# A row for the running sum in the key stage of gated linear attention, with the gate product one tile ahead

## The chip, the cores and the metric

One Trainium2 chip, eight cores, one launch. Each core runs the same program on its own input: the sequence up to and including its own 128 tokens, padded with zeros in front. The metric is the device time in microseconds (us) of the slowest core.

## The reference, cut to what matters

A decoder block: gated linear attention (GLA) beside RWKV-7, merged by gates, then an MLP. This case touches only the state that GLA carries from the earlier tokens into a core's own 128.

```python
h = _rmsnorm(x, norm_mix)                        # (1024 tokens, 1024)
log_a = log_sigmoid(g_al @ gla_a_w2 + gla_a_b) / 16   # one log decay per token and key channel (512)
# S_t = diag(alpha_t) S_{t-1} + k_t^T v_t
```

For a core's own tokens the state that comes in is the sum over earlier tokens s of k_s * exp(sum of log_a over the tokens after s) times v_s. The kernel computes the decayed keys k_dec of seven tiles of 128 earlier tokens, and from them GT = x^T k_dec, a 1024 by 512 matrix with which the state follows once the value weights are there.

## The kernel before, in words

The stage is `_gla_prefix` (the lines 226 to 415). It follows `_prepare`, which normalises and transposes x, and comes ahead of `_gla_own`. Each of these functions is a block of its own: the engines run their own instruction lists in it and meet at its end. GpSimd, VectorE, ScalarE, TensorE and SyncE are held together only by semaphores, and each runs its list in the order in which it is written.

The seven tiles (PREFIX = 7) are handled from the latest to the earliest, n = 0 to 6. For each:

- `gate(n)` on TensorE (L270): z = gate features times weights, 17 rows deep, 512 channels, plain float32. ScalarE then computes |z| (L326), exp(-|z|) (L328) and log(1 + ...) (L330), and VectorE min(z, 0) (L381) and la = min - log (L388), which is 16 times the log decay.
- `keys(n)` on TensorE (L278): 24 matmuls of 128x512, the key projection in three products of high and low parts.
- `sums(n)` on TensorE (L286, L287): R = ones^T after + later^T la. The matrix `later` is 1 where row i > column j, so that the second product sums the decays of the later tokens of the same tile; `after` holds, row by row, the sum of la over the tiles handled before, and the product with `ones` sums its rows and gives every token the total of all later tiles. Both are plain float32 and accumulate in one PSUM bank.
- GpSimd (L315) computes after(n) = after(n-1) + la(n-1).
- ScalarE: exp(R / 16) (L350); VectorE: times the keys (L394); then ScalarE rounds it to the high part (L339, `round_k`) and VectorE forms the low part (L375, `rest_of_k`), both one round later.

In round 0 VectorE also does the token shift of the two low-rank rates (L399, L401). In round 6 ScalarE waits for `keys(6)` to end, because the rounded x takes the room of the key weights: `round_x(0)` (L335) and `rest_of_x(0)` (L371). The product GT (L301) takes 21 matmuls for each of 8 blocks k and starts when x block 0 is split in two.

All buffers of a tile are double: the PSUM banks Z, K and R, and az, mz, la and decay. So TensorE's `keys(n)` waits for L394 of tile n-2, `gate(n)` for L381 and L326 of n-2, and `sums(n)` for L350 of n-2.

Of the kernel before, what the change touches and what calls it, by code (L numbers as in the profile page):

```python
# [9 lines left out]
ALU = mybir.AluOpType  # L10
ACT = mybir.ActivationFunctionType
# [7 lines left out]
HALF = 512  # L19
# [204 lines left out]
def _gla_prefix(nc, sems, d, x, hT_high, hT_low, w_k_high, w_k_low, raw_wa, raw_g, lora_wa, lora_g, gla_al, aw, GT, ring, cst):  # L224
# [3 lines left out]

    ones, later = cst["ones"], cst["later"]
    with ExitStack() as ctx:  # L230
        sb = lambda n, s=(P, HALF): ctx.enter_context(nc.sbuf_tensor(n, list(s), F32))
        az, mz, decay, la = ([GT[:, 2 * n + i, :] for i in range(2)] for n in range(4))
        after = [sb(f"g_after{i}") for i in range(2)]
        k_high, k_low = (ctx.enter_context(nc.sbuf_tensor(f"g_k_{n}", [P, PREFIX, HALF], F32R)) for n in ("high", "low"))
# [6 lines left out]
        bank = [ctx.enter_context(nc.psum_tensor(f"g_ps{i}", [P, HALF], F32)) for i in range(8)]  # L241
        pe_s = Steps(nc, sems, "g_pe", ["z", "k", "r"])
        act_s = Steps(nc, sems, "g_act", ["abs", "exp", "log", "decay"])
        dve_s = Steps(nc, sems, "g_dve", ["min", "la", "k_dec"])
        k_parts = {n: Steps(nc, sems, f"g_k_{n}", ["k"]) for n in ("high", "low")}
        x_parts = {n: Steps(nc, sems, f"g_x_{n}", [f"{k}" for k in range(KT)]) for n in ("high", "low")}
        pool_s = Steps(nc, sems, "g_pool", ["after"])
        gram = Steps(nc, sems, "g_gram", [f"{k}" for k in range(KT)])
# [14 lines left out]
        def _(pe):  # L263
            def gate(n):
                t = slice(tile(n) * P, (tile(n) + 1) * P)
                if n >= 2:
                    pe.wait_ge(dve_s.sem, dve_s.count("min", n - 2))
                if n >= 2:
                    pe.wait_ge(act_s.sem, act_s.count("abs", n - 2))
                pe.matmul(bank[Z[n % 2]][:], gla_al[:, t], aw[:], start=True, stop=True).then_inc(pe_s.step("z"), 1)  # L270

            def keys(n):
                t = slice(tile(n) * P, (tile(n) + 1) * P)
                if n >= 2:
                    pe.wait_ge(dve_s.sem, dve_s.count("k_dec", n - 2))
                for k in range(KT):
                    for i, (y, w) in enumerate(((hT_high, w_k_high), (hT_high, w_k_low), (hT_low, w_k_high))):
                        mm = pe.matmul(bank[K[n % 2]][:], y[:, k, t], w[:, k, :], start=k + i == 0, stop=k + i == KT + 1)  # L278
                mm.then_inc(pe_s.step("k"), 1)

            def sums(n):
                if n >= 2:
                    pe.wait_ge(act_s.sem, act_s.count("decay", n - 2))
                pe.wait_ge(pool_s.sem, pool_s.count("after", n))
                pe.wait_ge(dve_s.sem, dve_s.count("la", n))
                pe.matmul(bank[R[n % 2]][:], ones[:], after[n % 2][:], start=True, stop=False)  # L286
                pe.matmul(bank[R[n % 2]][:], later[:], la[n % 2][:], start=False, stop=True).then_inc(pe_s.step("r"), 1)  # L287
            for n in range(PREFIX):
                gate(n)
                keys(n)  # L290
                sums(n)
            for k in range(KT):

                if k == 2:
                    pe.wait_ge(dve_s.sem, dve_s.count("k_dec", PREFIX - 1))
                pe.wait_ge(x_parts["low"].sem, x_parts["low"].count(f"{k}"))
# [6 lines left out]

        @block.gpsimd
        def _(pool):
            nc.gpsimd.memset(after[0][:], 0.0).then_inc(pool_s.step("after"), 1)
            for n in range(1, PREFIX):
                if n >= 1:
                    pool.wait_ge(dve_s.sem, dve_s.count("la", n - 1))
                if n >= 1:  # L310
                    pool.wait_ge(pool_s.sem, pool_s.count("after", n - 1))
                if n >= 2:
                    if n >= 2:
                        pool.wait_ge(pe_s.sem, pe_s.count("r", n - 2))
                nc.gpsimd.tensor_tensor(after[n % 2][:], after[(n - 1) % 2][:], la[(n - 1) % 2][:], ALU.add).then_inc(pool_s.step("after"), 1)  # L315

        @block.scalar
        def _(act):
            A = nc.scalar.activation

            def gate(n):
                z = az[n % 2]
                act.wait_ge(pe_s.sem, pe_s.count("z", n))
                if n >= 2:
                    act.wait_ge(dve_s.sem, dve_s.count("la", n - 2))
# [11 lines left out]
            def round_k(n):  # L337
                act.wait_ge(dve_s.sem, dve_s.count("k_dec", n))
                A(k_high[:, n, :], decay[n % 2][:], ACT.Copy).then_inc(k_parts["high"].step("k"), 1)  # L339
            for n in range(PREFIX):  # L340
                gate(n)
                if n:
                    round_k(n - 1)
                if n == PREFIX - 1:
                    act.wait_ge(pe_s.sem, pe_s.count("k", n))
                    round_x(0)
                act.wait_ge(pe_s.sem, pe_s.count("r", n))
                if n >= 2:
                    act.wait_ge(k_parts["low"].sem, k_parts["low"].count("k", n - 2))
                A(decay[n % 2][:], bank[R[n % 2]][:], ACT.Exp, scale=1 / 16).then_inc(act_s.step("decay"), 1)  # L350
            round_k(PREFIX - 1)
# [14 lines left out]
        def _(dve):  # L366
# [9 lines left out]
            for n in range(PREFIX):  # L376
# [9 lines left out]
                if n >= 1:  # L386
                    dve.wait_ge(pool_s.sem, pool_s.count("after", n - 1))
                V.tensor_tensor(la[i][:], mz[i][:], az[i][:], ALU.subtract).then_inc(dve_s.step("la"), 1)  # L388
                if n:
                    rest_of_k(n - 1)  # L390
                if n == PREFIX - 1:
                    rest_of_x(0)
                dve.wait_ge(act_s.sem, act_s.count("decay", n))
                V.tensor_tensor(decay[i][:], bank[K[i]][:], decay[i][:], ALU.mult).then_inc(dve_s.step("k_dec"), 1)  # L394
                if n == PREFIX - 1:
# [1569 lines left out]
```

## Time and profile before

| | us |
|---|---|
| median of 3 runs | 994.05 |
| lowest, highest | 982.36, 1001.15 |
| the profiled execution, its time | 980.12 |
| its span on core 0, the slowest | 978.3 |
| spans of the eight cores | 966.7 to 978.3 |
| the stage, to the first matmul of GT, on core 0 | 55.0 to 115.5 |

The profiled execution is the one from which all rows are taken. It was 14 us below the median of the three timed runs. The span runs from the first to the last instruction of a core, and 1.8 us lie around it. An engine's busy time is the time in which it carries out instructions; the granted clock is the part of its full clock that TensorE had, on average, in a stretch.

### The profile page before, as it was taken

The page shows a single profiled execution, that of the slowest core. Times are in us where ns is not written, and L with a number is a line of the kernel's source. Part 1 is how long each engine was busy: PE and PEld are TensorE (multiplying, and loading weights), DVE is VectorE, ACT ScalarE, POOL GpSimd, SP SyncE. Part 2 cuts the span into 40 slices and gives each one's busy share as a digit, 9 for nine tenths or more (in the row PEclk, how much of TensorE's full clock was granted, in tenths as well). Part 3 has the DMA queues.
Part 4 walks back from the last instruction along what each step waited for, and adds up shares of the span by engine and source line. Part 5 has one row for each costly group of instructions (what it writes and reads, how often), then busy time and mean ns, then how long its engine had stood idle before and what let it go on. Part 6 is the DMA issues. An engine that isn't in the chain of part 4 may idle for free. (4 is left out here: it accounts for less than half of the span.)

```text
span 978.3 us, 36636 instructions; the slowest of 8 cores (966.7 to 978.3 us)
## 1 busy us (share of the span) xinstructions
PE 907.0 (93%) x16522; PEld 727.2 (74%) x16522; DVE 515.0 (53%) x1309; ACT 484.9 (50%) x1117; POOL 30.4 (3%) x36
## 2 busy tenths in 40 slices
PE   2999999998899999999989999999999899999996
PEld 2566688878789888888878888888888454457774
DVE  5523422105666575565676565866566222347864
ACT  7456711205365656545564555565546221146763
POOL 0012000001000000000000000000000000000000
PEclk9999999998999999999999999999999899999999
DMA  9100033631100011000020000100001478889991
GB/s 287 54 1 1 0 125 132 261 135 35 60 3 4 4 51 48 3 4 4 25 62 15 4 4 5 46 4 5 4 3 52 136 246 293 263 296 334 340 339 50
DMA packets 12782, 91.40 MB, mean 93 GB/s; under 512 B 2625, under 2 KB 4289, under 8 KB 8146
## 3 DMA queue, kind: packets, MB, share of 16 engines
q1 hardware_dynamic: 12626, 89.06, 26.9%
q8 instruction: 130, 2.13, 0.9%
q14 instruction: 26, 0.21, 0.1%
HBM read 88.53 MB, written 0.52 MB: 91 GB/s over the span
## 5 line engine op out<-in xcount | busy, mean ns | idle before, releaser
L841 PE MATMUL r_ps<-hT_high,r_w_parts 128*128 128x256 f32 x1024 | 233.8, 305 | 2.6 <-DVE r_w_parts L1249 1.8
L841 PEld LDWEIGHTS r_ps<-hT_high,r_w_parts 128*128 128x128 f32 x1024 | 175.1, 196 | 7.4 <-DVE r_w_parts L1249 2.4
L841 PE MATMUL r_ps<-hT_low,r_w_parts 128*128 128x256 f32 x512 | 147.6, 288 | 0.6 <-issue 0.6
L841 PEld LDWEIGHTS r_ps<-hT_low,r_w_parts 128*128 128x128 f32 x512 | 100.5, 196 | 1.5 <-issue 1.5
L940 PE MATMUL r_ps<-r_inv,r_belowT 32*32 32x16 f32 x4096 | 49.6, 181 | 23.9 <-DVE r_inv L1389 12.8
L1800 DVE TENSOR_TENSOR t_w_low<-w_tail,t_w_high 128x512 fp32r<-128x512 f32 x96 | 60.9, 687 | 15.6 <-ACT t_w_high L1734 15.0
L940 PEld LDWEIGHTS r_ps<-r_inv,r_belowT 32*32 32x32 f32 x4096 | 42.0, 106 | 31.0 <-DVE r_inv L1389 15.1
L1416 DVE COPY_PREDICATED r_inv<-c_pair_mask,r_ps 128x128 f32<-128x128 uint32 x64 | 21.2, 331 | 74.6 <-issue 74.6
L1734 ACT ACTIVATE t_w_high<-w_tail 128x512 fp32r<-128x512 f32 x96 | 54.9, 634 | 10.8 <-PE t_ps L1689 9.6
L1197 ACT ACTIVATE r_prod<-r_ps 128x128 f32<-128x128 f32 x64 | 17.7, 277 | 83.8 <-PE r_ps L940 82.1
L1223 ACT ACTIVATE r_faded<-r_state,r_small 128x64 f32<-128x64 f32 x120 | 35.1, 340 | 23.8 <-DVE r_state L1456 20.1
L1456 DVE SCALAR_TENSOR_TENSOR r_state<-r_ps,r_small,r_faded 128x64 f32<-128x64 f32 x120 | 28.2, 276 | 29.4 <-PE r_ps L1044 28.7
L1447 DVE TENSOR_TENSOR r_u<-r_ps,r_small 128x128 f32<-128x128 f32 x64 | 18.4, 287 | 45.7 <-PE r_ps L1024 45.7
L1226 ACT ACTIVATE r_z<-r_ps 128x128 f32<-128x128 f32 x64 | 17.2, 269 | 48.7 <-PE r_ps L1012 48.6
L953 PE MATMUL r_ps<-r_prod,r_invT 32*32 32x16 f32 x3072 | 36.6, 181 | 3.2 <-issue 2.9
L999 PE MATMUL r_ps<-r_vt,r_ka 64*64 64x64 f32 x512 | 36.8, 232 | 0.0
L953 PEld LDWEIGHTS r_ps<-r_prod,r_invT 32*32 32x32 f32 x3072 | 31.2, 106 | 7.5 <-issue 4.0
L999 PEld LDWEIGHTS r_ps<-r_vt,r_ka 64*64 64x64 f32 x512 | 25.5, 134 | 14.6 <-issue 9.0
L1030 PE MATMUL r_ps<-r_vt,r_kt 64*64 64x64 f32 x480 | 35.0, 231 | 0.0
L1203 ACT ACTIVATE r_solveT<-r_ps 128x256 f32<-128x256 f32 x16 | 6.2, 384 | 57.6 <-PE r_ps L970 57.6
L1012 PE MATMUL r_ps<-r_state,r_aprev 64*64 64x64 f32 x512 | 33.7, 221 | 0.9 <-DVE r_state L1456 0.5
L1044 PE MATMUL r_ps<-r_u,r_bt 64*64 64x64 f32 x480 | 32.1, 223 | 2.5 <-DVE r_u L1447 2.5
(329 smaller groups left out, 2028.1 us busy)
## 6 DMA issues: line engine op xcount, KB each, us to landing
w_tail<-in_w_tail SPq DMA_DIRECT2D x22, 2048.0 KB, 11.3
x<-in_w_gla SPq DMA_DIRECT2D x5, 2048.0 KB, 8.9
w_gla<-in_w_gla SPq DMA_DIRECT2D x3, 2048.0 KB, 9.0
x<-in_x SPq DMA_DIRECT2D x8, 512.0 KB, 8.9
r_spare<-in_w_rwkv_k SPq DMA_DIRECT2D x8, 512.0 KB, 3.6
r_spare<-in_w_rwkv_v SPq DMA_DIRECT2D x8, 512.0 KB, 3.5
r_work<-in_w_gates SPq DMA_DIRECT2D x2, 2048.0 KB, 10.2
r_spare<-in_w_gates SPq DMA_DIRECT2D x2, 2048.0 KB, 13.3
```

What stands on the lines that cost most here:

```text
L841: mm = pe.matmul(out[:, pair_cols(j)], x[:, kt, :], y[:, kt, tok], start=kt + n == 0, stop=kt + n == KT + 1)
L940: mm = pe.matmul(half_blocks(Z)[gs, c, :], below_t[gs, c, o * BASE:(o + 1) * BASE], columns(inv[gs, c, :], l, 0), start=True, stop=True)
L953: mm = pe.matmul(half_blocks(Y)[gs, c, :], turned_[gs, c, :], prod[gs, c, :], start=True, stop=True)
L999: pe.matmul(ZU[hs, tokens(j)], ka[i][hs, j * CH + c, :], v_tok[i][hs, j * CH + c, :], start=True, stop=False)
L1012: mm = pe.matmul(ZU[hs, tokens(j)], a_prev[u % 3][hs, tokens(j * CH + c)], now[hs, j, :], start=False, stop=True)
L1030: pe.matmul(NEW[hs, tokens(j)], k_tok[i][hs, j * CH + c, :], v_tok[i][hs, j * CH + c, :], start=True, stop=False)
L1044: mm = pe.matmul(NEW[hs, tokens(j)], b_tok[i][hs, j * CH + c, :], uu[hs, j, :], start=False, stop=True)
L1223: op = A(faded[:, j, :], state[c % 2][:, j, :], ACT.Copy, scale=decay_of(u, j, c))
L1416: V.copy_predicated(blocks(inv, l, 0), every(cst["pair_mask"][:, l + 1], l), packed(Y, l)).then_inc(di.step(f"inv{l}"), 1)
L1456: op = V.scalar_tensor_tensor(state[(c + 1) % 2][:, j, :], NEW[:, tokens(j)], decay_of(u, j, c), faded[:, j, :], ALU.mult, ALU.add)
L1734: A(part(j, q)[0][:], w[:, q, :], ACT.Copy).then_inc(high.step(f"{q}"), 1)
L1800: V.tensor_tensor(w_low[:], w[:, q, :], w_high[:].bitcast(F32), ALU.subtract).then_inc(low.step(f"{q}"), 1)
```

## The change

The sum of the later tiles is no longer kept row by row on GpSimd. It is kept as one row, `total`, of 512 numbers, and written over row 0 of la, which the strictly later sum never uses; `later` gets a row 0 of ones. One product then gives both sums. The next total is row 0 of the result plus the old row 0 of la, which VectorE computes again from az and mz. `gate(n + 1)` moves ahead of `sums(n)` on TensorE, and on ScalarE and VectorE the gate work of tile n + 1 moves ahead of the decay of tile n. The semaphores are split so that each still counts in one order.

```diff
-                pe.wait_ge(pool_s.sem, pool_s.count("after", n))
-                pe.wait_ge(dve_s.sem, dve_s.count("la", n))
-                pe.matmul(bank[R[n % 2]][:], ones[:], after[n % 2][:], start=True, stop=False)
-                pe.matmul(bank[R[n % 2]][:], later[:], la[n % 2][:], start=False, stop=True).then_inc(pe_s.step("r"), 1)
+                pe.wait_ge(dve_s.sem, dve_s.count("row", n))
+                pe.matmul(bank[R[n % 2]][:], later[:], la[n % 2][:], start=True, stop=True).then_inc(pe_s.step("r"), 1)
+            gate(0)
             for n in range(PREFIX):
-                gate(n)
                 keys(n)
+                if n + 1 < PREFIX:
+                    gate(n + 1)
                 sums(n)
...
-        @block.gpsimd
-        def _(pool):
-            nc.gpsimd.memset(after[0][:], 0.0).then_inc(pool_s.step("after"), 1)
-            for n in range(1, PREFIX):
...
-                nc.gpsimd.tensor_tensor(after[n % 2][:], after[(n - 1) % 2][:], la[(n - 1) % 2][:], ALU.add).then_inc(pool_s.step("after"), 1)
...
         # scalar
+            gate(0)
             for n in range(PREFIX):
-                gate(n)
+                if n + 1 < PREFIX:
+                    gate(n + 1)
                 if n:
                     round_k(n - 1)
                 if n == PREFIX - 1:
                     act.wait_ge(pe_s.sem, pe_s.count("k", n))
                     round_x(0)
                 act.wait_ge(pe_s.sem, pe_s.count("r", n))
+                if n + 1 < PREFIX:
+                    act.wait_ge(dve_t.sem, dve_t.count("sum", n))
...
         # vector
+            V.memset(total[0][:], 0.0).then_inc(cleared, 1)
+            def gate(n):
...
                 V.tensor_tensor(la[i][:], mz[i][:], az[i][:], ALU.subtract).then_inc(dve_s.step("la"), 1)
+                dve.wait_ge(dve_s.sem, dve_s.count("la", n))
...
+                V.tensor_copy(la[i][0:1, :], total[i][:]).then_inc(dve_s.step("row"), 1)
+
+            def to_total(n):
+                i = n % 2
+                dve.wait_ge(pe_s.sem, pe_s.count("r", n))
+                V.tensor_tensor(total[1 - i][:], bank[R[i]][0:1, :], az[i][0:1, :], ALU.subtract).then_inc(dve_t.step("sum"), 1)
+                dve.wait_ge(dve_t.sem, dve_t.count("sum", n))
+                V.tensor_tensor(total[1 - i][:], total[1 - i][:], mz[i][0:1, :], ALU.add).then_inc(dve_t.step("total"), 1)
+            gate(0)
+            for n in range(PREFIX):
+                i = n % 2
+                if n + 1 < PREFIX:
+                    to_total(n)
+                    gate(n + 1)
                 if n:
                     rest_of_k(n - 1)
...
-        "later": (i > j).astype(f32),
+        "later": ((i > j) | (i == 0)).astype(f32),
```

## Rows read from the trace of the kernel before

**Rows 1.** Stretch view, core 0: busy PE, PEld, DVE, ACT, POOL; clock; DMA share; GB/s.
```profile
55.00:115.50 60.50, 60.01 (x211) 38.33 (x211) 21.33 (x31) 39.84 (x49) 10.16 (x7) 1.00 0.00 1
```

**Rows 2.** Timeline of TensorE in rounds 0 and 1: start, length, instruction, count.
```profile
61.77 1.02 PE L286 MATMUL g_ps<-g_after,c_ones 128*128 128x512 f32 x2
...
63.58 1.12 PE L270 MATMUL g_ps<-c_gla_aw,gla_al 17*128 17x512 f32 x2
64.63 0.50 PE L278 MATMUL g_ps<-w_k_high,hT_high 128*128 128x512 f32 x1
...
70.34 1.02 PE L286 MATMUL g_ps<-g_after,c_ones 128*128 128x512 f32 x2
71.20 1.02 PE L287 MATMUL g_ps<-gla_GT,c_later 128*128 128x512 f32 x2
72.15 1.12 PE L270 MATMUL g_ps<-c_gla_aw,gla_al 17*128 17x512 f32 x2
```

**Rows 3.** Timeline of TensorE at the end of round 6 and the start of GT.
```profile
112.94 0.40 PE L278 MATMUL g_ps<-w_k_high,hT_low 128*128 128x512 f32 x1
113.17 1.02 PE L286 MATMUL g_ps<-g_after,c_ones 128*128 128x512 f32 x2
114.03 1.02 PE L287 MATMUL g_ps<-gla_GT,c_later 128*128 128x512 f32 x2
115.50 0.50 PE L301 MATMUL g_ps<-g_k_high,w_k_high 128*128 128x512 f32 x1 [0.45 <-DVE w_k_low L371]
```

**Rows 4.** Timeline of ScalarE: rounds 0 and 2, and round 6.
```profile
60.03 0.63 ACT L330 ACTIVATE gla_GT<-gla_GT 128x512 f32<-128x512 f32 x1
...
73.31 0.60 ACT L326 ACTIVATE gla_GT<-g_ps 128x512 f32<-128x512 f32 x1 [0.45 <-PE g_ps L270]
...
74.59 1.28 ACT L330 ACT_TABLE_LOAD   x1
75.88 0.63 ACT L330 ACTIVATE gla_GT<-gla_GT 128x512 f32<-128x512 f32 x1
76.42 0.61 ACT L339 ACTIVATE g_k_high<-gla_GT 128x512 fp32r<-128x512 f32 x1
...
113.37 0.95 ACT L335 ACTIVATE w_k_high<-x 128x896 fp32r<-128x896 f32 x1 [2.07 <-PE g_ps L278]
```

**Rows 5.** Timeline of VectorE: rounds 0, 1 and 6.
```profile
60.77 0.69 DVE L388 TENSOR_TENSOR gla_GT<-gla_GT 128x512 f32<-128x512 f32 x1 [3.27 <-ACT gla_GT L330]
...
64.92 1.22 DVE L399 TENSOR_TENSOR l_diff_wa<-l_raw_wa 128x1024 f32<-128x1024 f32 x1
66.17 1.29 DVE L401 SCALAR_TENSOR_TENSOR lora_wa<-l_diff_wa,c_norms,l_raw_wa 128x1024 f32<-128x1024 f32 x1
...
114.35 1.09 DVE L371 TENSOR_TENSOR w_k_low<-x,w_k_high 128x896 fp32r<-128x896 f32 x1 [2.19 <-ACT w_k_high L335]
```

**Rows 6.** Groups of VectorE instructions by shape: busy, mean ns, idle before.
```profile
L381 DVE TENSOR_SCALAR gla_GT<-g_ps 128x512 f32<-128x512 f32 x7 | 4.8, 690 | 11.3 <-ACT gla_GT L326 11.3
...
L202 DVE MEMSET gla_al<- 17x1024 f32 x1 | 0.9, 912 | 1.0 <-PEq L1957 1.0
L1470 DVE TENSOR_SCALAR branch_a<-branch_a 128x512 f32<-128x512 f32 x2 | 0.9, 428 | 3.6 <-ACT branch_a L1234 3.6
...
L577 DVE MEMSET o_scores<- 128x512 f32 x1 | 0.5, 485 | 0.1
```

**Rows 7.** Span and mean granted clock of a core.
```profile
core 0: 978.3 us, clock 0.975
...
core 4: 966.7 us, clock 0.986
```

**Rows 8.** Busy time and granted clock in three later stretches, core 0.
```profile
155.00:159.00 4.00, 2.76 (x23) 2.67 (x24) 1.98 (x7) 1.55 (x3) 0.00 (x0) 1.00 0.03 4
235.00:239.00 4.00, 1.66 (x10) 1.29 (x11) 3.30 (x11) 2.76 (x7) 2.73 (x8) 0.79 0.02 6
...
345.00:350.00 5.00, 5.00 (x68) 4.74 (x64) 3.63 (x12) 0.54 (x2) 1.04 (x1) 0.66 0.01 4
```

More of the change, by code:

```diff
@@ L224, in _gla_prefix @@
 def _gla_prefix(nc, sems, d, x, hT_high, hT_low, w_k_high, w_k_low, raw_wa, raw_g, lora_wa, lora_g, gla_al, aw, GT, ring, cst):
-    ones, later = cst["ones"], cst["later"]
+    later = cst["later"]
     with ExitStack() as ctx:
@@ L232, in _gla_prefix @@
         az, mz, decay, la = ([GT[:, 2 * n + i, :] for i in range(2)] for n in range(4))
-        after = [sb(f"g_after{i}") for i in range(2)]
+        total = [sb(f"g_total{i}", (1, HALF)) for i in range(2)]
         k_high, k_low = (ctx.enter_context(nc.sbuf_tensor(f"g_k_{n}", [P, PREFIX, HALF], F32R)) for n in ("high", "low"))
@@ L241, in _gla_prefix @@
         bank = [ctx.enter_context(nc.psum_tensor(f"g_ps{i}", [P, HALF], F32)) for i in range(8)]
-        pe_s = Steps(nc, sems, "g_pe", ["z", "k", "r"])
-        act_s = Steps(nc, sems, "g_act", ["abs", "exp", "log", "decay"])
-        dve_s = Steps(nc, sems, "g_dve", ["min", "la", "k_dec"])
+        pe_z, pe_s = Steps(nc, sems, "g_pe_z", ["z"]), Steps(nc, sems, "g_pe", ["k", "r"])
+        act_s, act_d = Steps(nc, sems, "g_act", ["abs", "exp", "log"]), Steps(nc, sems, "g_decay", ["decay"])
+        dve_s = Steps(nc, sems, "g_dve", ["min", "la", "row"])
+        dve_t, dve_k = Steps(nc, sems, "g_total", ["sum", "total"]), Steps(nc, sems, "g_k_dec", ["k_dec"])
         k_parts = {n: Steps(nc, sems, f"g_k_{n}", ["k"]) for n in ("high", "low")}
         x_parts = {n: Steps(nc, sems, f"g_x_{n}", [f"{k}" for k in range(KT)]) for n in ("high", "low")}
-        pool_s = Steps(nc, sems, "g_pool", ["after"])
+        cleared = sems.enter_context(nc.semaphore("g_cleared"))
         gram = Steps(nc, sems, "g_gram", [f"{k}" for k in range(KT)])
@@ L269, in gate @@
                     pe.wait_ge(act_s.sem, act_s.count("abs", n - 2))
-                pe.matmul(bank[Z[n % 2]][:], gla_al[:, t], aw[:], start=True, stop=True).then_inc(pe_s.step("z"), 1)
+                pe.matmul(bank[Z[n % 2]][:], gla_al[:, t], aw[:], start=True, stop=True).then_inc(pe_z.step("z"), 1)
             def keys(n):
@@ L322, in gate @@
                 z = az[n % 2]
-                act.wait_ge(pe_s.sem, pe_s.count("z", n))
+                act.wait_ge(pe_z.sem, pe_z.count("z", n))
                 if n >= 2:
-                    act.wait_ge(dve_s.sem, dve_s.count("la", n - 2))
+                    act.wait_ge(dve_t.sem, dve_t.count("total", n - 2))
                 A(z[:], bank[Z[n % 2]][:], ACT.Abs).then_inc(act_s.step("abs"), 1)
@@ L347, in _ @@
                 act.wait_ge(pe_s.sem, pe_s.count("r", n))
+                if n + 1 < PREFIX:
+                    act.wait_ge(dve_t.sem, dve_t.count("sum", n))
                 if n >= 2:
                     act.wait_ge(k_parts["low"].sem, k_parts["low"].count("k", n - 2))
-                A(decay[n % 2][:], bank[R[n % 2]][:], ACT.Exp, scale=1 / 16).then_inc(act_s.step("decay"), 1)
+                A(decay[n % 2][:], bank[R[n % 2]][:], ACT.Exp, scale=1 / 16).then_inc(act_d.step("decay"), 1)
             round_k(PREFIX - 1)
@@ L375, in rest_of_k @@
                 V.tensor_tensor(k_low[:, n, :], decay[n % 2][:], k_high[:, n, :].bitcast(F32), ALU.subtract).then_inc(k_parts["low"].step("k"), 1)
-            for n in range(PREFIX):
+            V.memset(total[0][:], 0.0).then_inc(cleared, 1)
+            def gate(n):
                 i = n % 2
@@ L385, in _ @@
                     dve.wait_ge(pe_s.sem, pe_s.count("r", n - 2))
-                if n >= 1:
-                    dve.wait_ge(pool_s.sem, pool_s.count("after", n - 1))
                 V.tensor_tensor(la[i][:], mz[i][:], az[i][:], ALU.subtract).then_inc(dve_s.step("la"), 1)
+                dve.wait_ge(dve_s.sem, dve_s.count("la", n))
+                if n:
+                    dve.wait_ge(dve_t.sem, dve_t.count("total", n - 1))
+                else:
+                    dve.wait_ge(cleared, 1)
+                V.tensor_copy(la[i][0:1, :], total[i][:]).then_inc(dve_s.step("row"), 1)
[11 more added lines that the diff above has]
+                    gate(n + 1)
                 if n:
@@ L392, in _ @@
                     rest_of_x(0)
-                dve.wait_ge(act_s.sem, act_s.count("decay", n))
-                V.tensor_tensor(decay[i][:], bank[K[i]][:], decay[i][:], ALU.mult).then_inc(dve_s.step("k_dec"), 1)
+                dve.wait_ge(act_d.sem, act_d.count("decay", n))
+                V.tensor_tensor(decay[i][:], bank[K[i]][:], decay[i][:], ALU.mult).then_inc(dve_k.step("k_dec"), 1)
                 if n == PREFIX - 1:
```

15 lines of the change are left out of this document (4 added, 11 removed).

## The prediction

> **What bounds the kernel now.** I read the spans of the cores first, then the busy time of each engine by stretch, then the timelines of the engines inside the stage. The stretch view says who sets the pace: from 55.0 to 115.5 us TensorE is busy 60.01 of 60.50 us at a granted clock of 1.00, while ScalarE has 39.84, VectorE 21.33 and GpSimd 10.16 us of work, and the DMA moves nothing [rows 1]. So only what shortens TensorE's own list, or the last hand-over to the product GT, can move the time here; GpSimd's work by itself is worth nothing. The chain of work that ended last does not reach back to this stage, so the argument goes by the stage's own timeline and the assumption that a shift of its end is passed on whole. I take this because no transfer is under way in the stage, the weights of the next stage are asked for only after x block 7 is split, and all engines meet at the end of the block: nothing behind it keeps a clock time of its own.
>
> A round on TensorE has four parts, read from start to start [rows 2]: gate product 63.58 to 64.63 = 1.05 us; 24 key matmuls 64.63 to 70.34 = 5.71; ones product 70.34 to 71.20 = 0.86; later product 71.20 to 72.15 = 0.95. Sum 8.57 us, seven times, with no idle time between rounds.
>
> **Part 1, the ones product goes.** In each of the rounds 0 to 5 TensorE's list loses 0.86 us [rows 2]: 6 x 0.86 = 5.16 us. The neighbours change too: the key matmuls are now followed by the gate product and this by the later product. The step into and out of the 17-row product costs up to 0.1 us more than the step between the two 128-row ones (0.95 and 1.05 against 0.86), and which of these steps remain in the new order no row shows. I take 0.86, the row itself, and 0.76 to 0.96 as its bounds: 4.6 to 5.8 us for six rounds.
>
> Round 6 gives nothing. GT starts at 115.50 and was released by the split of x block 0 on VectorE [rows 3]. That chain hangs on the end of the last key matmul, which starts at 112.94 and ends at 113.3: ScalarE rounds the block from 113.37 for 0.95 us [rows 4], VectorE subtracts from 114.35 for 1.09 us [rows 5]. So from 113.17, where the keys give way to the next product, to the first matmul of GT there are 2.33 us whatever stands in `sums(6)`. Today 0.86 and about 1.0 us of products lie in it and 0.45 us are idle; afterwards one product lies in it and about 1.3 us are idle. The seventh 0.86 is hidden there.
>
> **Part 2, the gate product one tile ahead.** On TensorE it costs nothing, the same product stands in another place, and seven of them remain. It must be paid for by waits, if at all. I set the end of `gate(n+1)` on TensorE to zero and follow the new lists in a middle round. TensorE: `sums(n)` 0 to 0.95, `keys(n+1)` to 6.66, `gate(n+2)` to 7.71, then `sums(n+1)`. ScalarE: |z| 0.60, exp 0.63, table load 1.28, log 0.63 [rows 4], so log is there at about 3.2; then rounding of tile n-1 (0.61), the table load 1.28 and the decay of tile n, read from a bank like |z| and so 0.60, from 5.1 to 5.7. Its work per round stays 5.6 us against a new round of 7.7.
>
> **Part 3, three operations more on VectorE.** Two for the total and one for the row, 1x512 each. No row shows a one-partition operation of this kind. A fill of 17x1024 takes 912 ns and one of 128x512 takes 485 ns, so the length per partition counts and not the number of partitions [rows 6]. For the two sums I take 0.69 as for 128x512 with a PSUM operand (690 ns). For the copy from SBUF to SBUF the nearest row is the one-input operation of 428 ns [rows 6], and I keep 0.43 to 0.69. VectorE's list in a round becomes: sum 1.0 to 1.7, total to 2.4, min to 3.0 (|z| was there at 0.65), la after the log 3.25 to 3.9, row to 4.6, low part to 5.2, product with the keys after the decay 5.7 to 6.4. TensorE needs the row at 7.7: 3.1 us of cover. It needs the product with the keys of tile n for `keys(n+2)` at 8.7: 2.3 us of cover. VectorE carries seven operations of 0.69, 4.8 us, in a 7.7 us round. The three operations are therefore put at zero, covered by the key matmuls; without that cover the two sums, the copy and the wait of la would be worth 2.1 us a round.
>
> What the new wait holds up: `to_total(n)` stands at the head of VectorE's list and waits for `sums(n)`; min, la and the row of tile n+1, the low part of n-1 and the product of n stand behind it. ScalarE's decay of n now also waits for the sum of n, which is there at 1.7 us where the decay comes at 5.1. Both waits end before ScalarE's log does, so they add nothing.
>
> **The first rounds by themselves.** `gate(0)` has all table loads ahead of it: the log ends at 60.66 [rows 4], la runs 60.77 to 61.46 [rows 5], the row is written by 62.15. TensorE now reaches `sums(0)` after `keys(0)` (61.77 [rows 2]) and `gate(1)`, at 62.8; cover 0.65 us, 0.9 with the short copy. In the old order TensorE came at 61.77 and got no wait. The decay of tile 0 now stands behind the gate work of tile 1 with three table loads (exp, log, exp): 62.85 + 0.60 + 1.28 + 0.63 + 1.28 + 0.63 + 1.28 + 0.60 = 69.2. VectorE's product ends at 69.9; TensorE wants it for `keys(2)` at 71.4, cover 1.5 us. Then VectorE does the token shift, 1.22 and 1.29 us [rows 5], to 72.4, and only then the total of tile 1, for which `sums(1)` was ready at 71.4; the row of tile 2 is written at 75.7 and wanted at 78.1, cover 2.4 us. All of them hold.
>
> **Part 4, GpSimd's work goes.** A fill and six additions, 10.16 us in all [rows 1], off the path: zero. That VectorE might run faster without it is excluded as a gain, as VectorE is not late anywhere in the stage.
>
> **The sum.** 980.12 - 5.16 = 974.96 us for an execution like the profiled one. That execution lies 13.9 us below the median of the three runs. The median is 994.05, and I put the same saving on it: 994.05 - 5.16 = 988.9 us, 0.5% less. A measurement of this kernel can't tell less than about 2% from no change.
>
> **Rivals.** (a) *The row becomes the wait.* Sums, row and the next sums form a chain over all tiles that did not exist. It costs what it is longer than its cover of 3.1 us, in each round. It would have to take 4.0 us longer than worked out to use up the whole gain, 994 us. For it: no row shows the one-partition operations, and there are four hand-overs between engines. Against it: VectorE's operations after another engine start within 0.1 us: the subtraction at 114.35 follows a rounding that ended at 114.32 [rows 4, 5]. Chance 0.05.
>
> (b) *The clock, slower than before.* The spans of the cores differ by their clock: 978.3 x 0.025 = 24.5 us lost on core 0, 966.7 x 0.014 = 13.5 us on core 4 [rows 7], and these 11 us are nearly the whole 11.6 us between the two spans. The same program lost a different amount on each core, so where the clock falls is partly chance, and a stage that ends 5 us sooner deals anew. One drop as at 345 to 350 (0.66 over 5 us [rows 8]) costs 1.7 us. With four drops more on the slowest core the gain turns: 988.9 + 6.8 = 995.7 us. The one place where the change itself could cause a drop is the new idle time of 1.3 us ahead of GT. At 155 to 159 us TensorE is idle 1.24 of 4 us and the granted clock stays at 1.00, at 235 to 239 it is idle 2.34 and the clock goes to 0.79 [rows 8]; 1.3 us is next to the first. A drop there would cost 1.7 us alone, 990.6 us. Chance of four or more: 0.12. (The Trainium skill, "TensorE: Matmul & The Clock Gate", Part 1, says that the throttled state is the default and that activity releases it. By that rule the longer gap speaks against this change; this trace shows gaps of both outcomes.)
>
> (c) *The clock, the other way*: three or more drops fewer, 988.9 - 5.1 = 983.8 us. Chance 0.08.
>
> (d) *The saving is absorbed behind the stage*, by a transfer that doesn't move with it: 994 us. Against it: the DMA is at 0.00 in the stage [rows 1]. Chance 0.03.
>
> **How the numbers follow.** The forecast keeps 0.72. Its own bounds are 994.05 - 5.8 to 994.05 - 4.6, but the base is the larger unknown: the lowest of the executions shown is 980.12 and the highest 1001.15. From 980.12 - 5.8 = 974.3 to 1001.15 - 4.6 = 996.6 the range holds the forecast on either base and the rivals as priced on the median: 974 to 997. Faster by over 2% needs under 974.2 us, 15 us more than the change has to give: 0.04. Slower by over 2% needs over 1013.9 us, some fifteen drops of clock more: 0.02. Within 2%: 0.94.
>
> **What would show it.** In the timeline of TensorE: rounds of 7.7 us instead of 8.57, with no idle time ahead of the later product; GT's first matmul at 110.3 instead of 115.5, with about 1.3 us idle ahead, still released by the split of x; three short VectorE operations of 0.4 to 0.7 us per round; ScalarE's decay no longer waiting for TensorE but following its table load. Wrong would be an idle time of TensorE ahead of the later product in every round, released by the row copy (rival a), GT's product with a clock below 1.00 (b), or a GT that starts 5 us sooner and a next stage that doesn't (d).

## The result, and the profile after

The changed kernel took 990.7 us (median of 18 runs), the kernel before 983.0 us in the 18 runs taken on the same chip beside it. The ratio is 1.0084, 95% interval 1.0047 to 1.0122: slower by 0.84%, some 8 us, where 5.16 us less had been forecast. The measured time lies inside the range of 974 to 997 us; the sign is wrong. (Executions in which a whole die is held at a lower clock are left out of all ratios and of the mean spans of its cores; they also make the highest times.)

The profiled execution of the changed kernel took 995.23 us. From its page: span, busy time and number of instructions of each engine, the granted clock of TensorE in 40 slices, and the queue that brings the instructions (packets, MB).

```profile
span 993.4 us, 36617 instructions; the slowest of 8 cores (970.0 to 993.4 us)
...
PE 922.0 (93%) x16508; PEld 741.5 (75%) x16508; DVE 524.5 (53%) x1329; ACT 485.6 (49%) x1117; POOL 20.5 (2%) x29
...
PEclk9999998888677999999999999999999799999999
...
q8 instruction: 130, 2.13, 0.9%
```

The same line of the page of before, core 0, span 978.3 us:

```profile
PE 907.0 (93%) x16522; PEld 727.2 (74%) x16522; DVE 515.0 (53%) x1309; ACT 484.9 (50%) x1117; POOL 30.4 (3%) x36
```

The seven `ones` products are 14 matmuls, as a plain float32 product counts two. They are gone, and TensorE is still busy 15 us longer. Its idle time is the same, 71.4 against 71.3 us, so on the slowest core of this pair the whole loss lies in the time that TensorE takes for its work.

**The stage itself.** Timeline of TensorE, changed kernel, core 5, rounds 1 and 2 and the step into GT, beside [rows 2, 3]:

```profile
69.64 1.12 PE L271 MATMUL g_ps<-c_gla_aw,gla_al 17*128 17x512 f32 x2
70.69 1.13 PE L286 MATMUL g_ps<-gla_GT,c_later 128*128 128x512 f32 x2
...
77.35 1.12 PE L271 MATMUL g_ps<-c_gla_aw,gla_al 17*128 17x512 f32 x2
...
86.11 1.12 PE L286 MATMUL g_ps<-gla_GT,c_later 128*128 128x512 f32 x2
...
108.08 1.02 PE L286 MATMUL g_ps<-gla_GT,c_later 128*128 128x512 f32 x2
110.67 0.50 PE L302 MATMUL g_ps<-g_k_high,w_k_high 128*128 128x512 f32 x1 [1.56 <-DVE w_k_low L363]
```

A round is 77.35 - 69.64 = 7.71 us (forecast 7.7), nothing waits ahead of the later product, and GT starts at 110.67, still released by the split of x, with 1.56 us idle ahead (forecast 110.3 and 1.3). The 0.3 us more come from a rounding of the keys that ScalarE has in hand from 108.02 to 108.65 us, when the last key matmul ends: it rounds x block 0 only after that. VectorE in round 2 of the same core, then ScalarE, beside [rows 4 to 6]:

```profile
79.56 0.68 DVE L389 TENSOR_TENSOR g_total<-g_ps,gla_GT 1x512 f32<-1x512 f32 x1 [1.82 <-PE g_ps L286]
80.28 0.68 DVE L391 TENSOR_TENSOR g_total<-g_total,gla_GT 1x512 f32<-1x512 f32 x1
...
82.53 0.42 DVE L384 COPY gla_GT<-g_total 1x512 f32<-1x512 f32 x1
```

```profile
82.25 1.28 ACT L342 ACT_TABLE_LOAD   x1
83.54 0.60 ACT L342 ACTIVATE gla_GT<-g_ps 128x512 f32<-128x512 f32 x1
```

The one-partition operations take 0.68, 0.68 and 0.42 us (taken: 0.69, 0.69, 0.43 to 0.69), and the row, written by 82.95, is there 3.2 us before the later product of the next tile at 86.11 (forecast: 3.1). The decay follows its table load. What was said of the stage happened, but for those 0.3 us.

**Behind the stage.** Mean over the eight cores of one profiled execution each, in us from the start; the second pair of kernels is the repeat described below. A stage starts with its first matmul; "RWKV ends" is the start of its last gate product.

| | GT starts | GLA's own stage starts | RWKV starts | RWKV ends | last matmul |
|---|---|---|---|---|---|
| before | 115.9 | 156.6 | 237.6 | 809.0 | 965.5 |
| changed | 110.9 | 151.1 | 235.9 | 814.1 | 971.6 |
| before, repeat | 116.2 | 156.9 | 237.3 | 808.2 | 965.1 |
| changed, repeat | 111.3 | 151.5 | 232.5 | 809.2 | 967.8 |

Five microseconds are saved at GT and are still there 40 us later. Then the RWKV stage, whose code the change doesn't touch, takes 578.2 and 576.7 us in place of 571.4 and 570.9. Behind it another 1.0 and 1.7 us are lost, which no run explains. In the first pair there is a further loss, between 160 and 250 us. The granted clock of cores 5 and 6 of the changed kernel in that stretch (columns as in [rows 1]):

```profile
161.00:248.00 87.00, 84.97 (x469) 70.91 (x467) 11.43 (x29) 16.27 (x27) 1.26 (x5) 0.81 0.37 135
```

```profile
161.00:248.00 87.00, 82.47 (x553) 71.09 (x551) 22.61 (x49) 24.54 (x46) 3.33 (x9) 0.98 0.45 159
```

Cores 4 and 5 stand at 0.81 for all of it and lose 16 us, the other six at 0.97 to 0.98; these two are the slowest cores of the execution (990.4 and 993.4 us). The experiments are about the loss in the RWKV stage; the other one comes back under what stays open.

### The profile page after: what moved, and what is told of

It reads as the page before. It is cut to its first block and busy times, and to the rows that moved or that the text cites. A ratio compares the mean times of both kernels' runs of the same rounds, so it can differ in the third digit from the quotient of the medians.

```text
span 993.4 us, 36617 instructions; the slowest of 8 cores (970.0 to 993.4 us)
## 1 busy us (share of the span) xinstructions
PE 922.0 (93%) x16508; PEld 741.5 (75%) x16508; DVE 524.5 (53%) x1329; ACT 485.6 (49%) x1117; POOL 20.5 (2%) x29
## 3 DMA queue, kind: packets, MB, share of 16 engines
q8 instruction: 130, 2.13, 0.9%
## 5 line engine op out<-in xcount | busy, mean ns | idle before, releaser
L850 PE MATMUL r_ps<-hT_high,r_w_parts 128*128 128x256 f32 x1024 | 235.9, 307 | 1.5 <-DVE r_w_parts L1258 1.3
L850 PEld LDWEIGHTS r_ps<-hT_high,r_w_parts 128*128 128x128 f32 x1024 | 177.1, 198 | 7.7 <-DVE r_w_parts L1258 2.0
```

The source lines that it names most:

```text
L850: mm = pe.matmul(out[:, pair_cols(j)], x[:, kt, :], y[:, kt, tok], start=kt + n == 0, stop=kt + n == KT + 1)
```

## The experiments

Kernels of one group ran on one chip and share the runs of the kernel before. Every edit is to the changed kernel unless it says otherwise. "Stage" is the length of the RWKV stage, mean over the cores of the profiled execution.

### First group: is it the lost work, the new order, or the clock?

`after_again` is the changed kernel once more. 

> The changed kernel once more, beside the kernel before on the same chip. In the first comparison it was slower by 0.84% although its stage ended 4.8 us sooner; the loss stood in the granted clock, most of it in one pair of cores at 0.81 for some 90 us. Theory A (the clock answers to the change: denser or shifted work costs more clock than the 5 us it saves): slower again, ratio 1.004 to 1.012, with the clock loss of the median core 4 to 8 us above that of before. Theory B (the clock loss was the luck of these executions): ratio 0.992 to 0.998.

`no_ones` is the kernel before, in its old order, without the `ones` product (the totals of the later tiles are left out of the result):

```diff
-                pe.matmul(bank[R[n % 2]][:], ones[:], after[n % 2][:], start=True, stop=False)
-                pe.matmul(bank[R[n % 2]][:], later[:], la[n % 2][:], start=False, stop=True)...
+                pe.matmul(bank[R[n % 2]][:], later[:], la[n % 2][:], start=True, stop=True)...
```

> The kernel before in its old order, with GpSimd's additions, but without the product with ones: the totals of the later tiles are left out of the sum, so the decays are those inside a tile only. TensorE's list loses the same 0.86 us a round; VectorE and ScalarE do what they did. Theory A1 (the clock answers to the stage ending sooner or to the missing product, however that is brought about): slower than before like the changed kernel, 1.004 to 1.012. Theory A2 (it answers to the new order or to the row operations): 0.994 to 0.997. Theory B (luck): 0.994 to 0.997.

`pad` puts a product of the old size back, into an unused bank, ahead of each later product; `fill_gap` puts two of them ahead of the last one only:

```diff
+                pe.matmul(bank[6][:], cst["ones"][:], la[n % 2][:], start=True, stop=True)
```

> The changed kernel with a product of ones and la put back on TensorE ahead of each later product, into a bank that nothing reads at that time. The stage then takes as long as before, in the new order and with the row operations. Theory A1 (the stage that ends sooner costs clock): 0.998 to 1.003, the time of before. Theory A2 (the new order or the row operations cost it): above before by 1% or more, 1.008 to 1.017. Theory B: 0.998 to 1.003.

> The changed kernel with two products of ones and la ahead of the last later product alone, so that TensorE's idle 1.56 us ahead of the product GT is filled with work and the stage still ends 5 us sooner. Theory A3 (the longer idle time ahead of GT costs the clock): 0.993 to 0.997. Theory A1 (the shift or the density of the whole stage): 1.004 to 1.012. Theory B (luck): 0.993 to 0.997.

This chip gave no ratio, only medians: before 1002.1, `after_again` 1004.87, `no_ones` 1003.2, `pad` 1002.63, `fill_gap` 998.38. Its cores 0 to 3 are 11 to 15 us slower than 4 to 7 in every kernel. The mean spans of its two dies (cores 0 to 3, 4 to 7) say more: against before (992.7 and 978.2 us), `after_again` is at +1.5 and +2.8, `no_ones` at +1.2 and +3.1, `pad` at -0.7 and -0.7, `fill_gap` at -1.8 and +1.1, each with an uncertainty of about 1. With 5 us of work saved one would expect -5. The stage took 575.2, 579.0, 568.6 and 573.9 us, each in one execution. So leaving out the products does it, without the row, the new order or the new waits; and putting the same work back takes it away. Filling the gap ahead of GT, with 4 of the 14 matmuls back, lies between: a part of the saving comes through, and the stage still takes 573.9 us.

### Second group: does the place of the work matter?

`before_b` and `after_b` repeat the two kernels. 

> The kernel before, unchanged, against itself: what a ratio is worth here, and its granted clock by stretch on this chip. Both theories: 0.996 to 1.004. Theory S (the clock loss comes with a stage that ends 5 us sooner) expects fewer cores at 0.81 between 155 and 235 us than in the changed kernel beside it.

> The changed kernel again, beside the three others. On the chip of the last call its cores lost 3.5 to 5.4 us more to the clock than those of before and did 2 to 2.6 us less work at full clock. Theories S (ends sooner) and D (key rounds without the slack of the ones product): the same again, mean span of the cores 1 to 3 us above before. Luck: 2 to 5 us below before.

`pad_early` puts six products back ahead of the first gate product, `pad_late` six behind the last matmul of GT, where TensorE is idle anyway. Six products are 12 of the 14 matmuls.

```diff
+            for _ in range(6):
+                pe.matmul(bank[6][:], cst["ones"][:], x[:, 0, 0:HALF], start=True, stop=True)
             gate(0)
```

```diff
+            pe.wait_ge(act_g.sem, act_g.count("0"))
+            for _ in range(6):
+                pe.matmul(bank[6][:], cst["ones"][:], k_high[:, 0, :].bitcast(F32), start=True, stop=True)
```

> The changed kernel with six products of ones and x (5.2 us) ahead of the first gate product. The rounds stay at 7.7 us and the stage ends when that of before ends. Theory D (the denser rounds cost the clock): the loss of the changed kernel stays and 5 us are added, mean span 5 to 8 us above before. Theory S (the sooner end costs it): the mean span of before within 1.5 us, as with the product inside each round.

> The changed kernel with six products of ones and the rounded keys (5.2 us) behind the last product of GT. Rounds and GT run 5 us ahead of before, and the own-token stage begins when that of before began. Theory S for the own-token stage (it matters when that stage begins): mean span of before within 1.5 us, few drops at 150 to 235 us beyond those of before. Theory D: 5 to 8 us above before.

| | us | ratio to before | 95% | stage |
|---|---|---|---|---|
| `before_b` | 979.83 | 0.9989 | 0.9971 to 1.0007 | 570.9 |
| `after_b` | 1000.74 | 1.0087 | 1.0034 to 1.0140 | 576.7 |
| `pad_early` | 985.71 | 1.0046 | 1.0025 to 1.0067 | 575.8 |
| `pad_late` | 982.79 | 1.0037 | 1.0018 to 1.0057 | 573.6 |

The us column is the median of all executions (before: 981.85). The loss repeats (1.0084, 1.0087; the second rests on four executions, hence its wide interval). But `pad_early`, with nearly as much TensorE work as before and ahead of everything, is slower than before: neither the amount of work nor the time at which the stage ends can be the cause. What it doesn't have is the old slack in the key rounds, and the old *number* of matmuls: it is 2 short. `pad_late` is 2 short as well and its stage takes 573.6 us. Which of the two counts, these runs don't tell; the third group does.

### What the traces say

The chain of waits names, for some pauses of TensorE, "issue": it waited for nothing that the profile shows. Waits of TensorE from 240 to 800 us, core 2, kernel before (`before_b`) and changed (`after_b`): who waited and for what, us in all, times, longest.

```profile
PE r_ps L940 <- DVE r_inv L1389: 12.8, 16, 1.6
...
PE r_ps L940 <- issue: 7.4, 11, 1.8
...
PE r_ps L953 <- issue: 2.4, 6, 0.6
```

```profile
PE r_ps L949 <- DVE r_inv L1398: 12.8, 16, 1.6
...
PE r_ps L949 <- issue: 10.0, 11, 3.3
...
PE r_ps L962 <- issue: 1.6, 3, 0.8
```

The largest wait for another engine is equal to the digit; the waits for nothing stand elsewhere and add up to more. I numbered TensorE's matmuls from the head of the kernel, from 0, and took, behind each, the median idle time over the eight cores that nothing in the profile ends. All that are 0.35 us or more in the RWKV stage of `before_b` and `after_b`:

| before: behind matmul | idle, us | changed: behind matmul | idle, us |
|---|---|---|---|
| | | 1606 | 0.47 |
| | | 2620 | 0.68 |
| 3380 | 0.64 | | |
| 4268 | 0.53 | 4269 | 0.91 |
| | | 4523 | 1.26 |
| 5409 | 0.67 | | |
| 6170 | 0.53 | 6171 | 0.59 |
| 7818 | 1.24 | 7819 | 1.21 |
| 8959 | 0.56 | | |
| | | 9848 | 0.50 |
| | | 10608 | 0.53 |
| | | 11496 | 1.02 |
| 12636 | 0.46 | 12637 | 0.60 |
| 13778 | 1.11 | | |
| | | 14667 | 0.97 |
| 15173 | 2.28 | 15174 | 3.61 |

All distances are multiples of 126.8, to within a matmul: 6170 to 7818 is 13 of them, 4269 to 4523 is 2, 11496 to 12637 is 9. The instruction queue on the page gives the same step: 16,522 matmuls in 130 packets are 127.1 for each, and 2.13 MB in 130 packets are 16.4 KB. So the pauses stand where one packet of TensorE's instructions ends and the next begins, on a grid that is fixed from the head of the program. The change moved the code by 14 matmuls against this grid, and now other places of the code fall on its lines. In most places a boundary costs less than 0.35 us or nothing, in nine of before and twelve of the changed kernel 0.5 to 3.6 us. (The Trainium skill, "Runtime: NRT & Kernel Launch", "Instruction fetch mechanics", has each engine's instructions arriving in 16 KiB blocks of 256. The size agrees with this queue. It calls the cost of a boundary "mostly hidden", since the engine takes instructions more slowly than they arrive; here it is not hidden at nine and at twelve boundaries of the RWKV stage, which is made of matmuls as small as 32x16.)

What follows such a pause costs as much again. TensorE of the changed kernel (`after_b`), core 0:

```profile
375.39 0.49 PE L962 MATMUL r_ps<-r_prod,r_invT 32*32 32x16 f32 x36
377.54 0.43 PE L962 MATMUL r_ps<-r_prod,r_invT 32*32 32x16 f32 x28 [1.65 <-issue]
...
380.93 1.06 PE L971 MATMUL r_ps<-r_inv,r_belowT 32*32 32x32 f32 x32
381.93 1.87 PE L888 MATMUL r_ps<-c_block_ones,r_work 128*128 128x2 f32 x8
```

The same place of the code in the kernel before (`before_b`), core 0; its lines are 9 lower:

```profile
374.79 0.73 PE L953 MATMUL r_ps<-r_prod,r_invT 32*32 32x16 f32 x64
...
377.81 0.69 PE L962 MATMUL r_ps<-r_inv,r_belowT 32*32 32x32 f32 x32
378.43 1.05 PE L879 MATMUL r_ps<-c_block_ones,r_work 128*128 128x2 f32 x8
```

64 matmuls that ran in one piece are cut after the 36th by 1.65 us, with every operand there. Soon after, from 380.93 us, the same 32 matmuls take 1.06 in place of 0.69 us. On core 4 of `after_b` it is the boundary near 627 us:

```profile
626.00 0.39 PE L949 MATMUL r_ps<-r_inv,r_belowT 32*32 32x16 f32 x25
628.06 0.73 PE L949 MATMUL r_ps<-r_inv,r_belowT 32*32 32x16 f32 x39 [1.68 <-issue]
628.72 0.58 PE L850 MATMUL r_ps<-hT_high,r_w_parts 128*128 128x256 f32 x1
629.10 0.41 PE L850 MATMUL r_ps<-hT_low,r_w_parts 128*128 128x256 f32 x1
```

A matmul that takes 0.28 us elsewhere takes 0.41. The granted clock of core 0 in slices of `after_b`, then of `before_b`:

```profile
375.00:380.00 5.00, 3.35 (x118) 3.09 (x114) 1.64 (x6) 2.46 (x8) 0.00 (x0) 0.93 0.06 18
380.00:385.00 5.00, 5.00 (x56) 4.59 (x56) 3.96 (x13) 0.38 (x1) 0.12 (x1) 0.50 0.01 3
385.00:390.00 5.00, 5.00 (x62) 4.48 (x60) 0.92 (x4) 0.86 (x3) 0.92 (x1) 0.50 0.00 0
```

```profile
375.00:385.00 10.00, 10.00 (x250) 8.92 (x239) 6.45 (x22) 3.27 (x11) 1.04 (x1) 1.00 0.02 4
385.00:390.00 5.00, 4.25 (x129) 3.82 (x125) 4.08 (x11) 3.39 (x11) 0.00 (x0) 1.00 0.01 3
```

0.50 is the lower of TensorE's two levels, 1.2 GHz. The row of 376 to 396 us has 0.66 on this core in `after_b` and 1.00 in `before_b`: 20 x 0.34 = 6.8 us lost in one drop. Most of the drops are shorter and cost 1.7 us.

### Third and fourth groups: the number of matmuls alone

If the boundary is the cause, matmuls that take next to no time must undo the loss. A tiny product is 32 by 32 by 16:

```diff
+                pe.matmul(bank[6][0:32, 0:16], cst["ones"][0:32, 0:32], la[n % 2][0:32, 0:16], start=True, stop=True)
```

`align` has one ahead of each later product, so that the count of before is back; `align_front` has all seven ahead of the first gate product (with `x` as operand); `align_twice` has two in each round, 14 matmuls more than before; `short_ones` is the kernel before with its `ones` product cut to the tiny one (totals left out).

> The changed kernel with one tiny product (32x32 by 32x16, into a bank nothing reads) ahead of each later product: TensorE's list has again as many instructions as before, at some 0.2 us a round instead of 0.86. Over all cores of each trace, TensorE's pauses in the RWKV stage with nothing to wait for stand at fixed places counted from the head of its list; in the changed kernel, 14 matmuls shorter, they fell on other code, and two new ones of 1.2 to 1.5 us (near 373 and 627 us) came with clock drops of 13.7 us beside them. Theory F (the pauses are tied to the place in the instruction stream, and the missing instructions moved them onto work that can't hide them): the pauses of before return, the RWKV stage takes 569 to 572 us instead of 576, and the stage ahead still ends 3.5 to 4.5 us sooner: ratio 0.994 to 0.998. Theory S (the sooner end costs the clock): 1.003 to 1.010 as in the changed kernel.

> The changed kernel with all seven tiny products ahead of the first gate product, so that the rounds are those of the changed kernel and only the place of all later instructions in TensorE's stream is that of before. Theory F: pauses as before in the RWKV stage, ratio 0.994 to 0.998. Theory D (the denser rounds cost the clock): 1.003 to 1.010.

> The changed kernel with two tiny products a round: TensorE's list is 14 matmuls longer than before instead of 14 shorter. Theory F: the pauses move again, 14 places the other way from before; the time of the RWKV stage is that of neither, with no sign known ahead, 566 to 578 us. Theory S or D: as the kernel with one tiny product, within 0.3%.

> The kernel before in its old order with GpSimd's additions, the product with ones shrunk to 32x32 by 32x16 into a bank nothing reads; the totals of later tiles are left out of the sum. It differs from the kernel without the product, whose RWKV stage took 579 us, only in keeping the number of TensorE's instructions. Theory F: pauses as before, ratio 0.994 to 0.998. Theory S: 1.003 to 1.010.

Then, on another chip, `after_c` is the changed kernel, `align_c` is `align_front` again, `align_half` has three tiny products in front (6 of the 14 matmuls), and `align_gap` has six in front and the seventh at full size behind the last matmul of GT, in TensorE's idle time:

```diff
+            for _ in range(6):
+                pe.matmul(bank[6][0:32, 0:16], cst["ones"][0:32, 0:32], x[0:32, 0, 0:16], start=True, stop=True)
             gate(0)
...
+            pe.wait_ge(act_g.sem, act_g.count("0"))
+            pe.matmul(bank[6][:], cst["ones"][:], k_high[:, 0, :].bitcast(F32), start=True, stop=True)
```

> The changed kernel once more, now on the same chip as the kernel with the tiny products. Theory F (place in the instruction stream): 1.003 to 1.010 of before, 0.7 to 1.2% above align_c. Luck of the chips: within 0.3% of align_c.

> The changed kernel with seven tiny products ahead of the first gate product, a second time. Theory F: 0.994 to 0.998 of before. Luck of the chips: within 0.3% of after_c.

> The same with three tiny products: 6 of the 14 matmuls are back. Theory F expects the pauses 8 places off those of before, and a time that depends on the code that stands there, between 0.996 and 1.008, not one halfway by rule. A theory in which only the mere time of the stage counts expects align_c within 0.1%.

> Six tiny products ahead and one of full size behind the last product of GT, where TensorE otherwise idles at the end of the stage; the count is that of before. If the clock drop near 152 us comes from that pause, no core shows it, the own-token stage takes 80.0 us on all cores instead of 80.0 or 81.6, and the mean span is 0.5 to 1.2 us below align_c. If the drop comes by chance, the spans of align_c.

| | matmuls against before | us | ratio to before | 95% | stage |
|---|---|---|---|---|---|
| `align` | 0 | 993.28 | 0.9966 | 0.9945 to 0.9987 | 571.3 |
| `align_front` | 0 | 992.86 | 0.9968 | 0.9940 to 0.9995 | 571.8 |
| `align_twice` | +14 | 995.99 | 0.9999 | 0.9978 to 1.0020 | 573.2 |
| `short_ones` | 0 | 994.78 | 0.9980 | 0.9958 to 1.0001 | 568.2 |
| `after_c` | -14 | 1010.37 | 1.0034 | 1.0014 to 1.0054 | 579.1 |
| `align_c` | 0 | 1010.76 | 0.9959 | 0.9909 to 1.0010 | 572.8 |
| `align_half` | -8 | 1004.35 | 0.9989 | 0.9962 to 1.0015 | 573.2 |
| `align_gap` | 0 | 999.09 | 0.9930 | 0.9912 to 0.9948 | 571.8 |

The us column is the median of all executions (before: 996.99 beside the first four, 1005.43 beside the last four). The ratio of `align_c` rests on three executions and is weak; `align_gap` has seven. The mean spans of the cores 0 to 3 and 4 to 7, over more executions, say the same of this chip: against before, `after_c` is at +4.0 and +3.0 us, `align_c` at -4.4 and -2.8, `align_gap` at -4.4 and -5.3, each with an uncertainty of about 1.

The table is read down the second column. With 14 matmuls fewer the kernel is slower than before; with the count of before and the work gone it is faster: 0.9966 and 0.9968 on one chip, 0.9930 on the other, where the changed kernel stands at 1.0034. `align_front` has the dense rounds of the changed kernel, so these don't cost it. With another count, more or fewer (`pad_early`, `pad_late`, `fill_gap`, `align_half`, `align_twice`), the stage took 573.2 to 575.8 us, with the count of before 568.2 to 572.8; the gain is smaller or none. The seven tiny products themselves cost 1.3 us (GT starts at 112.2 in `align_front`, at 110.9 in the changed kernel).

The clock says it more sharply than the times. The stretch from 376 to 396 us holds what follows matmul 4523, that from 620 to 640 us what follows matmul 11496. Cores with a granted clock under 1.00 there, all profiled executions:

| kernels | 376 to 396 us | 620 to 640 us | lost to the clock, 240 to 800 us |
|---|---|---|---|
| count of before (8 kernels, 64 cores) | 0 | 0 | 13.9 us |
| 14 fewer (5 kernels, 40 cores) | 17 | 20 | 17.6 us |

The last column is 560 us times (1 - clock), a mean over cores.

The five kernels with other counts make the link to the pauses closer still. The drop at 376 to 396 us occurs with 14 and with 10 matmuls fewer (2 of 8 cores of `fill_gap`), which are the kernels that pause behind matmul 4523; none of the 96 cores of the twelve kernels without that pause has it. The drop at 620 to 640 us occurs with 14, 10, 8 and 2 fewer (5, 4, 4 and 4 of 8 cores in `fill_gap`, `align_half`, `pad_early` and `pad_late`), which are the kernels that pause behind matmul 11496; none of the 72 cores of the nine without it has it. Core by core, each drop at these two places begins between 0.6 us before and 1.9 us after the end of the pause (54 drops, of which 17 and 18 in the 40 cores with 14 fewer; the windows of the table take in four cores whose drop belongs to something else and leave out two).

Rows 376 to 396 and 620 to 640 of core 0, `after_b` and `align_gap`:

```profile
376.00:396.00 20.00, 18.45 (x266) 16.10 (x266) 8.34 (x27) 5.50 (x18) 1.04 (x1) 0.66 0.01 3
...
620.00:640.00 20.00, 17.95 (x500) 15.89 (x500) 14.41 (x42) 10.84 (x29) 1.04 (x1) 0.91 0.10 29
```

```profile
376.00:396.00 20.00, 19.25 (x554) 17.28 (x547) 13.32 (x42) 6.94 (x21) 1.05 (x1) 1.00 0.01 4
...
620.00:640.00 20.00, 18.34 (x638) 16.34 (x637) 15.95 (x45) 14.49 (x38) 0.00 (x0) 1.00 0.10 30
```

The account of the stage closes. Means over the two groups of kernels: 577.6 us with 14 matmuls fewer, 570.9 us with the count of before, 6.8 us apart (from the unrounded values). The clock takes 17.6 - 13.9 = 3.7 us; 0.6 of these are the 0.81 clock of cores 4 and 5 of the changed kernel's first profile, which lasts there until 322 us and is not the boundaries' doing. TensorE's idle time from the first to the last matmul of the stage, all of it, is 38.0 us a core in place of 34.9, another 3.0 (unrounded). Together 6.7. Some 6 us of it belong to the count of matmuls, as the pairs without that 0.81 say by themselves: 576.7 - 570.9 = 5.8 on one chip, 579.1 - 572.8 = 6.3 on another.

**The version that beats both.** `align_gap` takes 0.993 of the time of before, interval 0.9912 to 0.9948, which is 5 to 9 us, and 0.9896 of the changed kernel's by the ratio of their ratios (0.993 / 1.0034). The forecast's saving of 5.16 us lies at the near edge of that interval.

## Why the prediction was wrong, point by point

- *TensorE's list, 6 x 0.86 us off, the seventh hidden.* Right, but for the 0.3 us by which ScalarE comes late to x block 0: GT starts 5.0 and 4.9 us earlier in the means of the two pairs, the own stage 5.5 and 5.4 us.
- *The gate product ahead, three VectorE operations, the new waits: nothing.* Right, with durations as taken. Rival (a), the row as the wait, did not happen.
- *The step that failed: "a shift of its end is passed on whole", because "nothing behind it keeps a clock time of its own".* Nothing behind does keep a time. But something behind keeps a *position*: the boundaries of TensorE's instruction packets, counted in instructions from the head of the program. The removed matmuls were costed by their 0.86 us alone, and their 14 places in the stream were taken to be worth nothing. They are worth some 6 us in the RWKV stage, more than the 5.16 us of work.
- *Rival (b), the clock slower.* The clock did fall more often. That its price of 6.8 us is near the loss in the stage is luck: the clock has 3.7 us of it, the pauses the rest, and one drop alone can cost 6.8. Its reason was not the one given either: it was treated as chance dealt anew, with the gap ahead of GT as the one place that the change could touch. The drops come at fixed places, behind pauses that the change put there, and 0 of 64 cores against 17 and 20 of 40 is no chance.
- *The gap ahead of GT.* It grew to 1.56 us. Filling it (`fill_gap`) left the stage at 573.9 us and part of the loss. Near 152 us the clock falls oftener with 14 matmuls fewer (28 of 40 cores between 148 and 160 us, 1.15 us a core) than with the count of before (24 of 64, 0.58 us). That is at most 0.6 us, and `short_ones` with 7 of 8 cores shows that the count doesn't settle it. Nor does the idle time behind GT: `align_gap`, which fills it, has the drop on 2 of 8 cores as `align_c` has.
- *Rival (d), absorbed by a transfer.* Nearest in form: a saving given back by something that doesn't move with the stage. It wasn't a transfer of data.
- *The base.* 994.05 us, the median of three runs, was high: 18 runs gave 983.0. The range, built from the lowest and highest of the runs, held; that 988.9 us came near 990.7 is luck, a base 11 us too high beside a change of the wrong sign.

**What stays open.** First, the size of the whole. Between the forecast (5.16 us less) and the measured ratio (some 8 us more) lie 13 us; the count of matmuls accounts for some 6. In the means over the cores the second pair shows 2.7 us more at the last matmul, of which 1.7 are lost behind the RWKV stage; the metric is the slowest core, which is the one with the dearest drops or with the 0.81 clock.

Second, the 0.81 clock. On the second group's chip, cores with a mean clock under 0.957 occurred in 9 of 12 executions of the changed kernel (all executions counted), 11 of 35 of before, 2 of 13 of `before_b`, 4 of 12 of `pad_early` and 0 of 12 of `pad_late`. It adds to the ratio there: the two executions of `after_b` at 982.3 and 983.3 us lie 0.3 to 0.4% above the 979.2 us of before, like the 1.0034 on the fourth group's chip, while one with cores 4 and 5 at 0.943 took 996.5 us. The level needs neither the change nor the shifted stream: in the first, third and fourth group every profile has it between 155 and 240 us on at least one pair of cores, those with the count of before too. In the fourth group all eight cores have it in all four profiles; this is core 4 of `align_c`:

```profile
161.00:248.00 87.00, 83.80 (x491) 70.90 (x491) 18.05 (x40) 20.33 (x37) 3.34 (x9) 0.86 0.39 145
```

The runs don't tell whether the shifted stream, the earlier end of the stage or something else favours it where it is not there anyway.

Third, why one boundary costs 3 us and the next nothing: the costly ones stand among the smallest matmuls, where a packet of 127 is used up soonest, but not every such boundary is costly. Fourth, that the pause brings about the drop rests on the order in time and on the counts above, strong as they are; a pause of the same length made on purpose at an unshifted count wasn't tried.

## What to carry to other kernels

Taking instructions out of an engine's list shifts all later ones against the boundaries at which its instructions arrive. In a program with long runs of very short matmuls that alone can be worth more than the work removed, either way. When a change in one stage moves the time of an untouched later stage, look there for pauses that wait for nothing, number the instructions from the head, and try the same change with a few tiny instructions added until the count is the old one; only then judge the change itself.

## What the runs showed of the hardware that was not expected

- TensorE's boundaries every 126.8 matmuls with their weight loads (16.4 KB): idle times of 0.5 to 3.6 us at nine to twelve places in the RWKV stage, the long ones (behind matmuls 7818 and 15173, to within two) in all eighteen profiles.
- Drops to 0.50 behind such a pause: 1.7 us each when short, 6.8 when long.
- A third granted level, 0.81, held for 87 us by cores 4 and 5 while cores 6 and 7 of the same die stood at 0.98 over the same stretch. (The Trainium skill, "TensorE: Matmul & The Clock Gate", Part 1, tells of a limiter that takes the whole die to 13/16 of the clock once three of its cores run dense matmuls. The level agrees, 0.81; that the die goes down as a whole does not, in this execution.) It comes in pairs of cores: in `fill_gap` cores 4 and 5 lose 2.8 us each to this level between 155 and 240 us, cores 6 and 7 of the same die nothing.
- An operation on one partition of 512 elements costs VectorE as much as on 128 partitions: 0.68 us against 690 ns in [rows 6]; the copy takes 0.42 us, against 428 ns for a one-input operation of 128x512.
